# A decoder trunk's prologue: identity first, x and value units loaded in the order of use

### What does this kernel compute?

```python
def _diff_attention(x, wqkv, wo, lam, subln_g, cos, sin, lambda_init):
    B, S, _ = x.shape
    qkv = x @ wqkv
    q, k, v = jnp.split(qkv, 3, axis=-1)
    ...
    lam_full = (jnp.exp(jnp.sum(lam32[0] * lam32[1])) - jnp.exp(jnp.sum(lam32[2] * lam32[3]))
                + lambda_init)
    ...
for i in range(DEPTH):
    ...
    x = _layer_norm(ALPHA * x + h, ln1_g[i], ln1_b[i])
    x = _layer_norm(ALPHA * x + _swiglu(x, ffn_w13[i], ffn_w2[i]), ln2_g[i], ln2_b[i])
```

### What does the change do?

SyncE loads the identity by itself first, then blocks of `x` and value units 0 to 3 in turns, then the rest of the constants. Each block has a semaphore of its own. TensorE turns two blocks, then runs the sequence that the kernel already uses between later stages (`turns_end`: values of unit 0 on the two blocks, third turn, unit 1, fourth turn, unit 2). GpSimd's loads wait for the fourth value unit. The bf16 copies of identity and mask and the work on lambda move behind splits of later value units.

```diff
+        def load_x(t):
+            sp.dma_start(x_nat[:, t, :], x[t * P:(t + 1) * P, :]).then_inc(x_loaded[t], 16)
+
+        def load_v(i, c):
+            load(unit0[i, "v"] + c, wqkv[i // 3, c * P:(c + 1) * P, 2 * D:3 * D])
+
-        for t in ORDER:
-            sp.dma_start(x_nat[:, t, :], x[t * P:(t + 1) * P, :]).then_inc(x_loaded, 16)
-        sp.dma_start(cst[:, :], constants).then_inc(cst_loaded, 16)
+        sp.dma_start(ident, constants[:, C_IDENT:C_IDENT + P]).then_inc(ident_loaded, 16)
+        load_x(ORDER[0])
+        load_x(ORDER[1])
+        load_v(0, 0)
+        load_x(ORDER[2])
+        load_v(0, 1)
+        load_x(ORDER[3])
+        for c in range(2, RING):
+            load_v(0, c)
+        sp.dma_start(cst[:, P:C_ALL], constants[:, P:C_ALL]).then_inc(cst_loaded, 16)
...
-                for c in range(KD):
-                    load(unit0[i, "v"] + c, wqkv[j, c * P:(c + 1) * P, 2 * D:3 * D])
+                for c in range(0 if i else RING, KD):
+                    load_v(i, c)
...
+        pool.wait_ge(raw_loaded[RING - 1], 16)
         pool.dma_start(cols[:, :], columns).then_inc(col_loaded, 16)
...
-        act.wait_ge(cst_loaded, 16)
-        nc.scalar.activation(ident_b[:, :], ident, ACT.Copy).then_inc(setup_act, 1)
-        nc.scalar.activation(mask_b[:, :], cst[:, C_MASK:C_MASK + P], ACT.Copy).then_inc(setup_act, 1)
-        for s in range(TB):
-            transposed(0, s)
-        for k in range(AHEAD + 1):
+        transposed(0, 0)
+        split_w(0)
+        transposed(0, 1)
+        for k in range(1, AHEAD + 1):
             split_w(k)
-        act.wait_ge(lam_prod, 1)
-        nc.scalar.activation(lam_s[:, :, :], lam_s[:, :, :], ACT.Exp).then_inc(lam_exp, 1)
+        transposed(0, 2)
+        transposed(0, 3)
...
                     split_w(unit0[i, "v"] + c + LEAD)
+                    if i == 0 and c == RING:
+                        act.wait_ge(cst_loaded, 16)
+                        nc.scalar.activation(ident_b[:, :], ident, ACT.Copy).then_inc(setup_act, 1)
+                        nc.scalar.activation(mask_b[:, :], cst[:, C_MASK:C_MASK + P], ACT.Copy).then_inc(setup_act, 1)
+                        act.wait_ge(lam_prod, 1)
+                        nc.scalar.activation(lam_s[:, :, :], lam_s[:, :, :], ACT.Exp).then_inc(lam_exp, 1)
...
-        pe.wait_ge(cst_loaded, 16)
-        pe.wait_ge(x_loaded, 16 * TB)
-        for s in range(TB):
-            turn(0, s)
-        for k in range(AHEAD + 1):
-            ahead(0, k)
-        pe.wait_ge(setup_act, 2)
+        pe.wait_ge(ident_loaded, 16)
+        turn(0, 0)
+        turn(0, 1)
+        turns_end(0)
```

More of the change, by code:

```diff
@@ L242, in build @@
     raw_loaded = [sem(f"raw_loaded{r}") for r in range(RING)]
-    x_loaded, col_loaded, cst_loaded, lam_loaded = sem("x_loaded"), sem("col_loaded"), sem("cst_loaded"), sem("lam_loaded")
+    x_loaded = [sem(f"x_loaded{t}") for t in range(TB)]
+    ident_loaded, col_loaded, cst_loaded, lam_loaded = sem("ident_loaded"), sem("col_loaded"), sem("cst_loaded"), sem("lam_loaded")
     ln_loaded, mix_loaded, stored = sem("ln_loaded"), sem("mix_loaded"), sem("stored")
@@ L793, in blocks, with lambdas, gains @@
                 transposed(b, TB - 1)
[L796 to L800, removed]
-        for s in range(TB):
-            transposed(0, s)
-        for k in range(AHEAD + 1):
-            split_w(k)
[L805 to L812, removed]
+        def lambdas():
+            dve.wait_ge(lam_loaded, 32)
+            l4 = lam_all[:, :, :].rearrange("p j (m s d) -> p j m s d", m=2, s=2)
+            prod = gate[:, 0, 0:4 * HD].rearrange("p (j m d) -> p j m d", j=2, m=2)
+            link(nc.vector.tensor_tensor(prod, l4[:, :, :, 0, :], l4[:, :, :, 1, :], ALU.mult))
+            nc.vector.tensor_reduce(lam_s[:, :, :], prod, AX.X, ALU.add).then_inc(lam_prod, 1)
+        def gains():
+            dve.wait_ge(lam_exp, 1)
+            link(nc.vector.tensor_tensor(neg_lam[:, :], lam_s[:, :, 1], lam_s[:, :, 0], ALU.subtract))
+            dve.wait_ge(col_loaded, 16)
+            for j in range(2):
+                c = col["subln_g", j]
+                nc.vector.tensor_scalar(neg_lam[:, j:j + 1], neg_lam[:, j:j + 1], lambda_init(3 * j), None, ALU.subtract)
+                g = nc.vector.tensor_scalar(gain[:, j:j + 1], cols[:, c:c + 1], (1.0 - lambda_init(3 * j)) * math.sqrt(2 * HD), None, ALU.mult)
+            link(g)
+        transposed(0, 0)
+        split_w(0)
+        transposed(0, 1)
+        for k in range(1, AHEAD + 1):
+            split_w(k)
+        transposed(0, 2)
+        transposed(0, 3)
         heads = 0
@@ L819, in _ @@
                     split_w(unit0[i, "v"] + c + LEAD)
+                    if i == 0 and c == RING - 1:
+                        lambdas()
+                if i == 0:
+                    gains()
+                    dve.wait_ge(cst_loaded, 16)
                 u0, H0, j3 = unit0[i, "qk"], heads, i // 3
@@ L1106, in turn @@
                 pe.wait_ge(x_new, TB * (b - 1) + s + 1)
+            else:
+                pe.wait_ge(x_loaded[t], 16)
             for k in range(KD):
@@ L1242, in scores @@
                         pe.wait_ge(v_done, TB * (i // 3 + 1))
+                        pe.wait_ge(setup_act, 2)
                     if c == 0:
```

### Where does the old version spend its time?

The page is one execution under the profiler, slowest core; times in us unless marked ns, Lnnn a source line. Parts: engine busy times, 40 slices in busy tenths (PEclk is TensorE's granted clock), DMA queues, the critical chain, the costliest instruction groups (busy, mean ns, idle before and its releaser), DMA issues.

```text
span 2355.7 us, 29361 instructions
## 1 busy us (share of the span) xinstructions
PE 2227.9 (95%) x10792; PEld 1837.6 (78%) x10792; DVE 1064.5 (45%) x1498; ACT 715.5 (30%) x1208; POOL 80.4 (3%) x98
## 2 busy tenths in 40 slices
PE   6998799999999889999999799999999979999998
PEld 5766588888888878888888688878886648888787
DVE  2576352223369976322334422233637745222334
ACT  2344332223232413222222322222324433222222
POOL 0000000000030002000000000000000000000000
PEclk9999799999999999999999899999999979999999
DMA  5211133332333005333332233323331103333231
GB/s 186 65 45 45 47 106 106 90 101 95 98 108 99 19 19 153 107 89 101 95 98 63 72 107 89 98 98 98 98 90 46 53 27 90 107 89 106 91 97 63
DMA packets 256390, 203.40 MB, mean 86 GB/s; under 512 B 6224, under 2 KB 235600, under 8 KB 256320
## 3 DMA queue, kind: packets, MB, share of 16 engines
q1 hardware_dynamic: 252688, 189.42, 26.7%
q0 software_dynamic: 3632, 13.02, 1.8%
HBM read 200.32 MB, written 2.10 MB: 86 GB/s over the span
## 4 chain that ended last, share of the span: by engine, by line
PE 75%; issue 22%; DVE 1%; ACT 1%; POOL 0%; DMA 0%; POOLq 0%; ACTq 0%; DVEq 0%
PE ps L1039 23%; PE ps L1040 23%; PE ps L1041 23%; PE ps L1343 3%; PE ps L1108 1%; DVE x_nat L766 1%; PE ps L1410 1%; ACT xT_hi L468 0%; PE ps L1119 0%; PE ps L1331 0%; PE ps L1364 0%; DMA raw<-in_w 0%; PE ps L1124 0%; DVE x_nat L750 0%; ACT prob L658 0%
## 5 line engine op out<-in xcount | busy, mean ns | idle before, releaser
L1039 PE MATMUL ps<-xT_hi,w_hi 128*128 128x512 f32 (+1 forms) x1752 | 678.3, 387 | 0.7
L1041 PE MATMUL ps<-xT_hi,w_lo 128*128 128x512 f32 (+1 forms) x1752 | 673.6, 385 | 0.0
L1040 PE MATMUL ps<-xT_lo,w_hi 128*128 128x512 f32 (+1 forms) x1752 | 673.3, 384 | 0.0
L705 DVE TENSOR_TENSOR w_lo<-raw,w_hi 128x1024 fp32r<-128x1024 f32 x338 | 414.3, 1249 | 362.3 <-ACT w_hi L455 361.8
L455 ACT ACTIVATE w_hi<-raw 128x1024 fp32r<-128x1024 f32 x338 | 355.8, 1058 | 696.6 <-PE ps L1041 693.0
L1041 PEld LDWEIGHTS ps<-xT_hi,w_lo 128*128 128x128 f32 x1752 | 329.2, 188 | 65.8
L1039 PEld LDWEIGHTS ps<-xT_hi,w_hi 128*128 128x128 f32 x1752 | 329.2, 188 | 65.2 <-issue 1.7
L1040 PEld LDWEIGHTS ps<-xT_lo,w_hi 128*128 128x128 f32 x1752 | 329.4, 188 | 63.1
L1024 DVE TENSOR_TENSOR hid<-gate,ps 128x512 f32 (+1 forms) x88 | 60.5, 687 | 673.9 <-PE ps L1041 673.9
L1039 PE MATMUL ps<-w_hi,a_hi 128*128 128x512 f32 x832 | 327.2, 393 | 10.8 <-ACT a_hi L458 10.8
L1041 PE MATMUL ps<-w_hi,a_lo 128*128 128x512 f32 x832 | 325.7, 391 | 0.0
(11 more groups left out here) (123 smaller groups left out, 1814.9 us busy)
## 6 DMA issues: line engine op xcount, KB each, us to landing
raw<-in_w SPq DMA_DIRECT2D x264, 512.0 KB, 4.0
raw<-in_wqkv SPq DMA_DIRECT2D x48, 512.0 KB, 3.8
raw<-in_pw SPq DMA_DIRECT2D x24, 512.0 KB, 4.0
raw<-in_wo SPq DMA_DIRECT2D x16, 512.0 KB, 3.5
ln_gb<-in_g POOLq DMA_DIRECT2D x8, 512.0 KB, 4.2
ln_gb<-in_b POOLq DMA_DIRECT2D x8, 512.0 KB, 5.8
x_nat<-in_x SPq DMA_DIRECT2D x4, 512.0 KB, 6.1
out<-x_nat SPq DMA_DIRECT2D x4, 512.0 KB, 2.6
```

The costliest lines, as they stand in the source:

```text
L705: nc.vector.tensor_tensor(weight_lo(u), raw[:, r, :], weight_hi(u).bitcast(f32), ALU.subtract).then_inc(w_lo_done, 1)
L1039: nc.tensor.matmul(dst, lhs[0], rhs[0], start=start, stop=False, skip_group_check=check)
L1040: nc.tensor.matmul(dst, lhs[0], rhs[1], start=False, stop=False, skip_group_check=check)
L1041: return nc.tensor.matmul(dst, lhs[1], rhs[0], start=False, stop=stop, skip_group_check=check)
```

### How long did it take before?

| | |
|---|---|
| median of 3 runs | 2359.86 us (2354.95 to 2360.16) |
| profiled execution, its own time | 2357.53 us |
| its span | 2355.7 us |
| TensorE matmuls busy | 2227.9 us (95%) |
| VectorE busy | 1064.5 us (45%) |
| ScalarE busy | 715.5 us (30%) |
| chain that ended last | PE 75%, issue 22% |
| HBM traffic over the span | 86 GB/s |

### Faster or slower?

New time over old: 0.9949, so faster.

The changed kernel took 2345.08 us (median of 5 runs, 2344.68 to 2347.48), beside 2356.34 us for the kernel before (5 runs, 2354.95 to 2360.16): 11.26 us less, ratio 0.9949 with a 95% interval of 0.9936 to 0.9963. The change was worth 0.9 us more than the 10.4 that were forecast, which is within the interval (8.7 to 15.1 us).

A forecast was written before the change was run, and what follows sets the result against it. TensorE was taken to bound the kernel; its prologue would end near 23.3 instead of 34.13 us, 10.8 earlier, less perhaps 1 for hand-offs, carried to the end. This gave 2349.5 us, range 2345 to 2354.

The forecast's parts named there:

- TensorE bounds the kernel, so an earlier first matmul moves the end: Whole kernel: TensorE busy 95% of the span, waits almost all its matmuls, so a late first value matmul delays the end.
- The first value matmul at about 11, set by the landing of the first value unit at 7.0: Prologue: unit lands at 7.0, ScalarE splits it (1.06), VectorE makes two passes of 1.22; first value matmul about 11 us.
- Without GpSimd's loads a load every 1.3 us: Start of the kernel: without GpSimd's loads, a 512 KB load should follow every 1.3 us at 413 GB/s.
- 36 matmuls at 9.65 us and two turns at 2.6: Prologue on TensorE: 36 matmuls cost 9.65 us again, two turns between them 2.6, ending near 23.3 instead of 34.13.
- The 9.65 taken as a fixed price, low clock included: Prologue: the 36 matmuls' 9.65 us was taken to include the lower clock after the idle, 0.66 in the first stretch.
- The lead is carried to the end, less perhaps 1 us for hand-offs: After the prologue: the 10.8 us gain, less perhaps 1 for hand-offs, is carried to the end; later value units land early.
- The starting point: Whole kernel: the time before the change, 2359.86 us as median of three runs, from which the forecast subtracted 10.4.
- The slower case: Prologue: clock stays low and TensorE waits some 10 us for units behind the constants: 2362 us; slower by over 0.3%: 0.03.

### Why was the prediction right in direction and short in size?

The main cause of the 11.26 us is that the data for the first value matmul arrives and is split much earlier: that matmul begins at 11.89 instead of 24.48 us, and from the end of the prologue (TensorE's return to value unit 0 for the last two blocks, at 23.40 instead of 34.13) it runs the same work 10.73 us ahead. With the identity loaded by itself, each block waited for by itself and the new order of ScalarE and VectorE, but with the old order of loads, GpSimd's early loads and all four turns ahead of the values, the lead was 4.56 us and the kernel took 2352.17 us; putting `x` and the value units in the order of use and GpSimd's loads behind them brought 9.34 more; the interleaving of turns and values then took 3.17 back.

Two steps of the forecast failed. Inside the prologue it let the landing of the first value unit set the first value matmul, at about 11 us; the first turn and the passes behind it set it, at 11.89. A miss the other way, the 36 matmuls of the prologue and two turns in 11.51 us instead of 12.25, made this good by luck. Behind the prologue it took something off the lead for hand-offs, 10.8 us down to 10.4; no such loss showed, and the lead was 12.8 us at the last layer norm. The time itself was also forecast from a median of three runs that stood 3.5 us above that of five.

- **TensorE bounds the kernel, so an earlier first matmul moves the end.** Right. Busy time was the same (2227.2 against 2227.9 us), and the lead of 10.7 us after the prologue was 10.8 at the sixth head and 12.8 at the last layer norm.
- **The first value matmul at about 11, set by the landing of the first value unit at 7.0.** This step failed: the size was 0.9 short, and the mechanism was another. Its terms, 7.0 for the landing, 1.06 for ScalarE's split and two passes of 1.22 on VectorE, add up to 10.5; the rest of the 11 had no row behind it. The first block arrived at 5.26 instead of 4.4, half of this because its issue stood 0.45 behind that of the identity. TensorE's first 16 transposes took 3.65 us, where half of the 5.25 that the kernel before took for 32 would be 2.6; the path had no term for them. ScalarE began the first block's copy at 7.24 and the unit's split right behind it at 8.16 without waiting for a load; then VectorE had three passes to make, not two. So the first turn and the passes behind it set the start, not the unit's landing. Landing takes over when it is delayed: with `x` and the constants ahead of the value units ScalarE waited 3.45 us for it and the prologue ended 3.7 us later.
- **Without GpSimd's loads a load every 1.3 us.** Right: the rate held about 410 GB/s over the stretch, 6.25 to 8.75 us, in which it had dipped before. With these loads started at once it fell to 72 GB/s near 7 us, and the prologue ended 2.5 us later.
- **36 matmuls at 9.65 us and two turns at 2.6.** Measured 11.51 in place of 12.25, a turn taking 1.03 us at full clock. This made good what the first matmul lost: the prologue ended at 23.40 against a forecast of 23.3. That the two misses cancelled was luck.
- **The 9.65 taken as a fixed price, low clock included.** This step missed what the interleaving costs. With all four turns done first, TensorE waits at most 0.61 us between them and goes on into the values; the clock was granted at 1.00, a matmul from the second on took 0.39 to 0.40 us, and 36 of them took 8.07, so the prologue ended at 20.23. In the changed kernel TensorE idled 2.98 us ahead of the values, and the clock then stood at 0.50, which is 1.2 of 2.4 GHz, between 14 and 16 us, where a matmul took 0.63. The Trainium skill, on its page "TensorE: Matmul & The Clock Gate" (Part 1), says that "the default state is throttled, and activity releases the throttle"; these traces agree, with 0.50 after the idle and 1.00 again by 18 us.
- **The lead is carried to the end, less perhaps 1 us for hand-offs.** It was carried, but the deduction failed: the lead grew by 2.1 us between the two profiled executions, 1.3 of it from the sixth attention head to the first layer norm, where the clock falls to the lower level. In the four kernels that undo parts of the change it grew too, by 0.75 to 2.2 us beside the same execution of the kernel before. From that head to that layer norm the kernel before took 81.55 us and the five others 80.2 to 81.0, so a part of the growth may belong to that one execution. The times do not show it beyond the noise: the kernel with a lead of 4.56 us at the end of the prologue had a median 5.7 us below 2357.9, that of 13 runs of the kernel before beside it, with an interval of 3.1 to 7.5. Why a shift of the start should shorten that stretch is open; it was not tried.
- **The starting point.** The forecast subtracted 10.4 us from 2359.86, the median of three runs. Two more runs moved that median to 2356.34. Of the 4.4 us by which 2349.5 exceeds 2345.08, 3.5 are this and 0.9 is the gain. The gain itself is not sharper than its interval, 8.7 to 15.1 us: beside the median of 13 later runs of the kernel before, 2357.9, it would be 12.8.
- **The slower case** (a low clock all through the prologue, and TensorE waiting for later units behind the constants) did not come: the clock was back at 1.00 by 18 us, and from 15 to 40 us TensorE was busy throughout.

### What carries over to other kernels?

Split off the small operand that gates the first work, and issue loads in the order in which they are used, with everything that is wanted late behind them: here that moved the start of the main engine's work on values from 24.5 to 11.9 us. Of these 12.6 us the interleaving left 10.7 at the end of the prologue, and a kernel bound by that engine kept them to the end. Ask of each piece of work what idle time it could fill: two turns that delayed the values by only 0.27 us when they ran ahead of them cost about 1.8 us when they were put between them, and the low clock behind the idle stretch that they left cost about 1.6 more. Behind the loads, count every pass of every engine on the way to the first matmul, in the order in which its queue holds them.

### What did the runs show of the hardware?

The first transposes of a run are slow while the clock's column reads 1.00. In the changed kernel the first 16 took 3.65 us (0.23 us each) and eight at 16.31 us took 1.03 (0.13 each). In the kernel with only the early identity eight at 10.76 took 1.09, and the next eight, at 13.32 behind a wait of 1.48 us, took 1.97 again, with a granted clock of 0.50 from 13 to 16 us. The first pace is thus that of the lower level, though the window over it reads as follows in the kernel after (the third number from the right is the granted clock):

```profile
5.00:10.00 5.00, 3.65 (x16) 3.28 (x16) 1.70 (x2) 2.76 (x3) 0.00 (x0) 1.00 1.02 414
```

Matmuls show the same. With GpSimd's loads started at once and nothing else changed, TensorE idled 4.94 us ahead of the values, and seven of its first matmuls took 0.63 us each, as at 0.50 in the changed kernel; the column reads 1.00 over them:

```profile
16.10 0.63 PE L1070 MATMUL ps<-f_lo,xT_hi 128*128 128x512 f32 x1
```

```profile
15.00:20.00 5.00, 5.00 (x22) 4.07 (x21) 2.14 (x2) 2.25 (x3) 0.00 (x0) 1.00 1.02 410
```

So ahead of the first fall that the records show, the pace of the instructions tells more of the clock than its column does.
